# Two heads' products with V in turn on TensorE's two column halves, and one projection piece moved

## What was changed

`times_v` takes a pair of heads and issues the four products of both in turn, even head to partitions 0 to 63, odd head to 64 to 127. It is called once, in the odd step, for the two heads of the pair before; at the end of a layer once for the last pair. The fifth of the eight projection pieces (index 4) moves from the odd step to the end of the even step. In S5, `outputs` issues two groups in turn; the odd groups' results move from partitions 0 to 63 of bank 3 to its partitions 64 to 127, and the copy reads them there.

```diff
@@ S5Mix.tensor, outputs(q)
-            for g in range(8):
-                r, h = g // 2, 64 * (g % 2)
-                out = ps[0:S5_CH, 2 + g % 2, r * P:(r + 1) * P]
-                mm(out, self.ug[:, 8 * q + g], self.taps[q % 3][:, g], start=True, stop=False)
+            for r in range(4):
+                out = [ps[64 * i:64 * i + S5_CH, 2 + i, r * P:(r + 1) * P] for i in range(2)]
+                for i in range(2):
+                    mm(out[i], self.ug[:, 8 * q + 2 * r + i], self.taps[q % 3][:, 2 * r + i], start=True, stop=False)
                 for a in range(2):
-                    last = mm(out, self.st[q % 2][a][h:h + 64, r], self.v0[q][a][h:h + 64, 144 * r + 16:144 * r + 144], start=False, stop=a == 1)
+                    for i in range(2):
+                        h = slice(64 * i, 64 * i + 64)
+                        last = mm(out[i], self.st[q % 2][a][h, r], self.v0[q][a][h, 144 * r + 16:144 * r + 144], start=False, stop=a == 1)
@@ S5Mix.scalar
-                last = act(..., ps[0:S5_CH, 2 + a, :].rearrange(...), ACT.Copy)
+                last = act(..., ps[64 * a:64 * a + S5_CH, 2 + a, :].rearrange(...), ACT.Copy)
@@ FoxAttention
-    def times_v(self, e, s):
-        e.wait_ge(m.sem["pt_ready"], m.at("pt_ready", 3 * (s + 1)))
-        if s % 2 == 0 and s:
-            e.wait_ge(m.sem["o_taken"], m.at("o_taken", s // 2))
-        h = 64 * (s % 2)
+    def times_v(self, e, p):
+        e.wait_ge(m.sem["pt_ready"], m.at("pt_ready", 3 * (2 * p + 2)))
+        if p:
+            e.wait_ge(m.sem["o_taken"], m.at("o_taken", p))
         for b in range(ST):
             part, at = self.PT_AT[b]
-            last = nc.tensor.matmul(m.ps[h:h + 64, 7, b * P:S], self.v(b, s), self.pt[s % 2][part][:, at:at + (ST - b) * P], start=b == 0, stop=b == ST - 1)
-        last.then_inc(m.sem["pv_done"], 1)
+            for i in range(2):
+                last = nc.tensor.matmul(m.ps[64 * i:64 * i + 64, 7, b * P:S], self.v(b, 2 * p + i), self.pt[i][part][:, at:at + (ST - b) * P],
+                                        start=b == 0, stop=b == ST - 1, skip_group_check=True)
+        last.then_inc(m.sem["pv_done"], 2)
@@ FoxAttention.tensor
-            self.project(e, p, () if even else (4, 5))
+            self.project(e, p, () if even else (5,))
             if s:
                 self.turn(e, s - 1, 0)
                 self.turn(e, s - 1, 1)
-            if s >= 2:
-                self.times_v(e, s - 2)
+            if not even and s >= 3:
+                self.times_v(e, s // 2 - 1)
             self.logits(e, s, 2)
             self.project(e, p, (0, 1) if even else (6, 7))
             ...
             self.logits(e, s, 3)
-            self.project(e, p, (2, 3) if even else ())
+            self.project(e, p, (2, 3, 4) if even else ())
             ...
-        self.times_v(e, self.heads - 2)
-        self.times_v(e, self.heads - 1)
+        self.times_v(e, self.heads // 2 - 1)
```

More of the change, by code:

```diff
@@ L932, in scalar @@
             for a in range(2):
-                last = act(self.y[q % 2].rearrange("p j (r g c) -> p g r j c", g=2, c=C5)[:, a], ps[0:S5_CH, 2 + a, :].rearrange("p (g j c) -> p g j c", g=4, c=C5), ACT.Copy)
+                last = act(self.y[q % 2].rearrange("p j (r g c) -> p g r j c", g=2, c=C5)[:, a], ps[64 * a:64 * a + S5_CH, 2 + a, :].rearrange("p (g j c) -> p g j c", g=4, c=C5), ACT.Copy)
             last.then_inc(m.sem["y_taken"], 1)
```

## What the kernel has to compute

```python
# attention with forgetting (the latent attention ends in the same product with v)
logits = jnp.einsum('bhqd,bhkd->bhqk', q_b, k) * scale
logits = logits + c_b[..., :, None] - c[..., None, :]
p = jax.nn.softmax(jnp.where(mask, logits, -jnp.inf), axis=-1)
return jnp.einsum('bhqk,bhkd->bhqd', p, v)
...
# S5
bu = jnp.einsum('gpc,bsgc->bsgp', b_bar, u_g)
_, states = lax.associative_scan(combine, (lam_seq, bu), axis=1)
y = jnp.einsum('gcp,bsgp->bsgc', c_mat, states).real.reshape(B, S, D_MODEL)
y = y + d.astype(F32) * u
```

## Baseline

| | before |
|---|---|
| time, median of 3 runs (lowest to highest) | 4062.7 us (4062.31 to 4064.3) |
| profiled execution: its time / its span | 4062.85 us / 4061.1 us |
| PE busy | 3769.1 us (93%) |
| DVE busy | 2069.4 us (51%) |
| ACT busy | 1079.2 us (27%) |
| POOL busy | 1070.7 us (26%) |
| mean granted clock of TensorE | 0.953 |

### One profiled run, no edit

The page is one execution under the profiler, slowest core; times in us unless marked ns, Lnnn a source line. Parts: engine busy times, 40 slices in busy tenths (PEclk is TensorE's granted clock), DMA queues, the critical chain, the costliest instruction groups (busy, mean ns, idle before and its releaser), DMA issues. The chain is left out here.

```text
span 4061.1 us, 44371 instructions
## 1 busy us (share of the span) xinstructions
PE 3769.1 (93%) x16819; PEld 2901.1 (71%) x16819; DVE 2069.4 (51%) x2631; ACT 1079.2 (27%) x1480; POOL 1070.7 (26%) x835
## 2 busy tenths in 40 slices
PE   7889999968999979999898999997899999789999
PEld 6657888746788858887566888762578877357887
DVE  4446555774554475445345545565443346544334
ACT  3442122112222122222333212333222223332221
POOL 0443624600363426350342635001200000130000
PEclk9999999978999989999889999987999999889999
DMA  3105444122444324442112444210133321013332
GB/s 102 52 21 125 128 125 114 54 59 58 114 132 132 107 75 129 135 118 84 52 32 72 139 122 125 87 34 21 42 93 94 91 81 55 21 32 83 88 104 78
DMA packets 554319, 346.08 MB, mean 85 GB/s; under 512 B 33270, under 2 KB 535420, under 8 KB 554172
## 3 DMA queue, kind: packets, MB, share of 16 engines
q1 hardware_dynamic: 540348, 293.79, 25.9%
q0 software_dynamic: 13824, 50.34, 4.3%
HBM read 341.01 MB, written 3.08 MB: 85 GB/s over the span
## 5 line engine op out<-in xcount | busy, mean ns | idle before, releaser
L1271 PE MATMUL ps<-h_hi,w_hi 128*128 128x512 f32 x2880 | 1142.0, 397 | 36.4 <-DVE h_lo L1192 12.3
L1272 PE MATMUL ps<-h_lo,w_hi 128*128 128x512 f32 x2880 | 1126.1, 391 | 0.0
L1273 PE MATMUL ps<-h_hi,w_lo 128*128 128x512 f32 x2880 | 1125.7, 391 | 0.0
L1233 DVE TENSOR_TENSOR w_lo<-w,w_hi 128x2048 fp32r<-128x2048 f32 (+2 forms) x294 | 663.6, 2258 | 168.3 <-ACT w_hi L1226 166.2
L1226 ACT ACTIVATE w_hi<-w 128x2048 fp32r<-128x2048 f32 (+2 forms) x294 | 507.2, 1726 | 707.8 <-PE ps L1273 633.9
L1271 PEld LDWEIGHTS ps<-h_hi,w_hi 128*128 128x128 f32 x2880 | 543.8, 189 | 156.4 <-issue 37.4
L1273 PEld LDWEIGHTS ps<-h_hi,w_lo 128*128 128x128 f32 x2880 | 543.4, 189 | 115.1
L1272 PEld LDWEIGHTS ps<-h_lo,w_hi 128*128 128x128 f32 x2880 | 544.1, 189 | 108.3 <-issue 0.5
L1362 DVE TENSOR_TENSOR sg<-sg,ps 128x512 f32<-128x512 f32 x132 | 90.8, 688 | 719.3 <-ACT sg L1347 719.3
L1271 PE MATMUL ps<-a_hi,w_hi 128*128 128x512 f32 x1056 | 411.9, 390 | 0.0
L1273 PE MATMUL ps<-a_hi,w_lo 128*128 128x512 f32 x1056 | 411.0, 389 | 0.0
(11 more groups left out here) (471 smaller groups left out, 4132.1 us busy)
## 6 DMA issues: line engine op xcount, KB each, us to landing
w<-in_ffn_w_gate_up SPq DMA_DIRECT2D x176, 512.0 KB
w<-in_w_ada POOLq DMA_DIRECT2D x96, 512.0 KB, 6.9
w<-in_ffn_w_down SPq DMA_DIRECT2D x64, 704.0 KB
w<-in_w_gate_up SPq DMA_DIRECT2D x88, 512.0 KB
w<-in_w_down SPq DMA_DIRECT2D x32, 704.0 KB
w<-in_fox_w_in SPq DMA_DIRECT2D x32, 512.0 KB
w<-in_w_in SPq DMA_DIRECT2D x14, 1024.0 KB
w<-in_fox_w_in SPq DMA_DIRECT2D x8, 1024.0 KB
```

Of the source, the lines that this page charges most:

```text
L1233: last = nc.vector.tensor_tensor(lo, raw, hi.bitcast(F32), ALU.subtract)
L1271: nc.tensor.matmul(out, hi, a[0][:, k, :], start=k == 0, stop=False)
L1272: nc.tensor.matmul(out, hi, a[1][:, k, :], start=False, stop=False)
L1273: return nc.tensor.matmul(out, lo, a[0][:, k, :], start=False, stop=k == kt - 1)
```

## A guess before measuring

The prediction took TensorE as nearly full in the first attention and pace-setting in S5's last three blocks. Savings of 25 + 12 + 4 + 9 - 2 = 48 us gave 4015 us, range 3990 to 4038.

## Timing with the edit

Run time stayed within half a per cent, down by 0.28%.

The changed kernel took 4050.8 us (median of 13 runs, 4035.2 to 4056.6) against 4062.3 us (13 runs, 4051.1 to 4067.8): a ratio of 0.9972, interval 0.9962 to 0.9982. It is 11.5 us faster. Forecast were 48. The execution that was profiled took 4056.6 us, the longest of the 13, so that the traces show only a part of the 11.5 us.

A forecast was written before the change was run, and what follows sets the result against it.

The forecast's parts named there:

- Two products in different column halves run side by side: Paired products with V in both attentions: two column halves work at once, so a pair costs about 2.30 us at full clock.
- S5, 9 us less at its end, nothing in the first five blocks: S5's outputs(): last three blocks save half of 6.7 us each, about 9; first five only wait longer, +2 in all.
- The second attention, 12 us in inner pairs: Second attention, no projection: next to all of a 2.3 us times_v goes, 2.0 x 6 = 12 us saved.
- The last pairs, 1 us each: Four last pairs, at the attention layers' ends: 1 us saved each, 4 in all, though they must wait for both copies.
- The first attention, 1.8 us x 14 pairs = 25 us: First attention's inner pairs: the even step loses 3.99 us of times_v, less 1.3 and 0.9; 1.8 x 14 = 25 saved.
- 1.3 for a new wait: First attention's even step: the next projection waits for VectorE's low parts of q and k, giving back about 1.3 us.
- 0.9 for matmuls at the lower clock: First attention's even step: 0.9 us allowed for matmuls running at the lower clock after the new idling.
- the move: First attention: no cost was forecast for moving a projection piece from odd to even step; it changes no sum.

## Afterwards

### Why the prediction was wrong

**Two products in different column halves run side by side: right.** Forecast was a pair of heads' products with V in about 2.30 us. The pair took 2.31. In a kernel that took 4008.3 us with the two heads' products issued in turn, issuing one head's products after the other's instead, all else equal, made it 4049.9.

**S5, 9 us less at its end, nothing in the first five blocks: right, but by a window read short.** The stretch fell from 116.1 to 106.5 us, 9 of it behind the last wait for VectorE's weights; that wait grew from 2.17 to 6.09 us. With the S5 part of the change alone the kernel took 4050.3 us. The forecast took half of 6.7 us per block, but its window had only seven of the eight groups: a block's outputs took 8.08 us, and 4.13 after.

**The second attention, 12 us in inner pairs: nearly right in the stage, not for the kernel.** The two layers got 4.1 and 6.5 us shorter in the profiled execution (13.2 us together in the kernel with the moved projection piece put back). But the untouched code between them took 666.1 us instead of 659.6, and so it did in all three kernels in which the first of these layers took 66.7 us: 124 records without a wait, 34.0 us at a clock of 0.80 before and 40.5 at 0.66 after. Where it took 64.2 or 64.3 us, the code between took 657.9 to 659.4. The forecast had no term for a low clock that moves to another stage.

**The last pairs, 1 us each: wrong, small.** From the last head's first logits to the last products with V layer 0 took 16.2 us before and 17.8 after; with the waits of the even steps filled with matmuls of no use, 16.2 in both. The pair's products got shorter, but wait until the odd head's probabilities are copied too. And the projection behind started at the low clock: 13.42 us for its first 48 matmuls instead of 10.97, in both layers.

**The first attention, 1.8 us x 14 pairs = 25 us: this step failed.** Measured were 0.2 us per inner pair in layer 0 and 0.6 in layer 3, and nothing over the whole stage (208.9 and 209.8 us before, 209.4 and 209.4 after). The forecast credited every even step with the 3.99 us that its product with V took in one of them, and took off 1.3 for a new wait and 0.9 for matmuls at the lower clock. But 1.69 of the 3.99 never belonged to the product: at full clock it takes 2.30. They were the price of a granted clock that had fallen to 1.2 GHz, behind waits of 1.17, 0.90 and 0.65 us at the start of the step. The forecast let this price fall from 1.69 to 0.9 us per even step. Filling the waits shows what it was: the even step takes 14.16 us and filled 12.76 in the kernel before, 15.36 and filled 13.19 in the changed one. So the price rose, from 1.40 us to 2.17. (It was under 1.69 before because two of seven even steps kept full clock with the same waits.) Taking the product out put projection matmuls in its place, with one more wait ahead of them.

The terms then add up. The product at full clock gives 2.30 us per inner pair and the new wait takes about 1.4 (forecast 1.3). That leaves 0.9, and (12.76 + 12.20) - (13.19 + 10.83) = 0.94 was measured with filled waits. The clock's price takes 0.77 of it, and 0.17 stays in layer 0. Over the 14 pairs of both layers the missing 1.2 to 1.6 us per pair make some 20 of the 36 us by which the forecast was off.

So the main cause of the small gain is the lower clock. Over the steps of heads 1 to 13 of layer 0 the mean granted clock was 0.94 before and 0.87 after. With matmuls of no use added in the waits of the first attention, so that it stayed at 1.00, the kernel before took 4043.9 us and the changed one 4008.3: 35.6 us instead of 11.5. By the profiled executions 10 us of that difference arise in the first attention itself. The rest lies mostly in S5, the second attention and the code between its layers, where nothing was added and the low clock fell otherwise; what moves it there stays open.

The moved projection piece is at most a small part: with it back in the odd step the kernel took 4046.2 us in one series and 4039.7 in another, 5.6 us under the change over all fourteen executions. The forecast put the move at nothing. It costs about 1.4 us in the first pair of each layer, where the odd step doesn't get shorter by it, and 0.07 in an inner pair.

The Trainium skill, TensorE: Matmul & The Clock Gate, Part 1, says that "the default state is throttled, and activity releases the throttle". The kernels with added matmuls agree: nothing but useless activity was added in the even steps, and the mean clock over thirteen steps rose from 0.94 to 1.00 in the kernel before and from 0.87 to 1.00 in the changed one.

### What to carry to other kernels

Before crediting a removed matmul with its time, read the granted clock of its stretch, and in more than one repetition of it: time above the full-clock time belongs to the low clock, and will be charged to whatever comes next. When faster matmuls on a nearly full TensorE leave more waits, put useless matmuls into a free PSUM bank there, sized to end before the wait does. Here that alone gave 18.4 us or more to the kernel before, and the change was worth 35.6 us on top of it instead of 11.5. Products of at most 64 columns should be issued in turn to both halves, even where it means calling them once for two heads. A gain in one stage is safe only when the stages behind it have been timed too.

### What the runs showed of the hardware

- The clock fell where no single wait was longer than 1.17 us: in the changed kernel's step of head 6 it was low behind waits of 1.17 and 0.90 us, with three small matmuls between them. In the kernel before, waits of 1.17, 0.90 and 0.65 us left it at 1.00 in layer 0's steps of heads 4 and 12, while the steps of heads 6 and 8 with the same waits had a mean of 0.88. With two of the three filled (0.90 left open) it was 1.00 over heads 1 to 13.
- Two series of products to different column halves overlapped in part even without alternating: 3.93 us for the pair issued in program order, against 2.31 in turn and 2 x 2.30 apart.
- The same instructions took 659.6 or 666.1 us between the layers of the second attention, and 116.1 to 119.1 us in S5, by where the low clock fell.
- One execution took 14,368.8 us. Its matmuls of 128x512 took 1223 ns on average (402 in the changed kernel's profile), and TensorE was busy for 99% of it. Its trace has no record of the granted clock, so what held TensorE back there stays open.
